# Turned weight passes, two megabytes of the second expert in free buffers, and a reordered selection, in a hybrid S5/mLSTM/MoE step

## What was changed

Two megabytes of expert 1's gate matrix (the first half of its rows) are loaded into four free places (`AHEAD`), behind the first loads of expert 0's gate. Expert 1 reads them there, and slot 0 gets expert 2 in the first pass: the loop of transfers carries slot 0 one expert further than the other slots. On TensorE the ranks are followed by expert 0's bias rows, its gather and then the counts; VectorE makes `sel` directly behind the ranks and the count table later. The sum of `b_down` is scattered from four row groups of `yb`. The last pass is taken out of the loop, and the last 64 tokens of the final norm are folded onto 128 partitions.

```diff
+        AHEAD = [[ahead[:, 0:512], ahead[:, 512:D]], [BT_row[:, 0:512], BT_row[:, 512:D]],
+                 [zz(D, 512), zz(D + 512, 512)], [rows[:, 0:512], att[:, 0:512]]]
...
             for s in (0, 2):
                 load_first(s)
...
+            sp.wait_ge(rows_out, 16)
+            for i, dst in enumerate((ahead[:, :], BT_row, zz(D, D))):
+                sp.dma_start(dst, wexp[0][1, 0, :, i, :]).then_inc(ahead_full, 16)
+            for hf in range(2):
+                sp.dma_start(AHEAD[3][hf], wexp[0][1, 0, :, 3, 512 * hf:512 * hf + 512]).then_inc(ahead_full, 16)
             sp.wait_ge(out_done, 5)
             for s in (8, 10):
                 load_first(s)
-            def load_pass(e, n):
-                for s in range(0, RING, 2):
-                    wait_read(sp, s, n)
-                    sp.dma_start(w4(s), wexp[s // 4][bass.ds(e, 1), s % 4 // 2].rearrange("a p i n -> (a p) i n")).then_inc(slot_full[s], 16)
-
-            with sp.Fori(1, NE) as p:
-                load_pass(p, p)
+
+            def load_slot(s, e, n, beyond=0):
+                wait_read(sp, s, n)
+                sp.dma_start(w4(s), wexp[s // 4][beyond:][bass.ds(e, 1), s % 4 // 2].rearrange("a p i n -> (a p) i n")).then_inc(slot_full[s], 16)
+
+            with sp.Fori(0, NE - 2) as p:
+                load_slot(0, p, p + 1, 2)
+                for s in range(2, RING, 2):
+                    load_slot(s, p, p + 1, 1)
+            for s in range(2, RING, 2):
+                load_slot(s, NE - 1, NE - 1)
...
+            pe.wait_ge(bt_full, 96)
+            bias_rows(1)
             pe.wait_ge(xn_ready, 2 * TT)
-            gather(1, 0)
+            gather(1, 0, sel_first)
+            counts()
             gather_T(0)
...
             def project(n, s0, srcT, dst, done, biased):
                 for k in range(KD):
                     s = s0 + k // 2
-                    if k % 4 == 0:
-                        pe.wait_ge(slot_full[s], n * 16 + 16 * (USED0[s] + 1))
+                    from_ahead = n is SECOND and s0 == 0 and k < 4
+                    if from_ahead and k == 0:
+                        pe.wait_ge(ahead_full, 16 * 5)
+                    elif k % 4 == 0:
+                        loads = USED0[s] + (0 if s == 0 and n is not FIRST else 1)
+                        pe.wait_ge(slot_full[s], n * 16 + 16 * loads)
...
-                    if k % 4 == 3:
+                    if k % 4 == 3 and not from_ahead:
                         last.then_inc(pair_free[s // 4] if k < KD - 1 else done, 1)
...
+            gate_up(NE - 2, NE - 1, NR - 1)
+            gather(NR, 1)
+            hidden_T(NE - 2)
+            gather_T(NE - 1)
+            scatter_last(NR - 1)
+            down(NE - 2)
+            gate_up(NE - 1, NE)
...
+            finish(extra)
```

More of the change, by code:

```diff
@@ L37 @@
 EPS = 1e-6
+BIAS = 0
+FIRST, SECOND = 0, 1
 WARM = 10
@@ L47 @@
 for _name, _n in (("ident", P), ("ones", P), ("triu", P), ("slot", SLOTS), ("tloc", NT), ("amask", 448),
-                  ("seqm", NB), ("seq4", NB // 2), ("gsum", 36), ("half", 2), ("par", 2), ("npar", 2), ("imask", NI), ("start", NT),
+                  ("seqm", NB), ("seq4", NB // 2), ("gsum", 36), ("pair", P), ("half", 2), ("par", 2), ("npar", 2), ("imask", NI), ("start", NT),
                   ("hot", NE + 2), ("pidx", 1), ("halfpi", 1)):
@@ L77, in hybrid_step @@
         small = sb("small", [P, 1280])
+        ahead = sb("ahead", [P, D])
         cnt_i = sb("cnt_i", [1, 1 + EXTRA], I32)
@@ L194, in hybrid_step @@
         gfin = ring[:, 8 * SW:8 * SW + D]
+        gfold = ring[:, 8 * SW + D:8 * SW + D + 512]
         p_tok = zz(5632, TT * 256).rearrange("p (t d) -> p t d", t=TT)
@@ L258, in hybrid_step @@
         shifted = sem("shifted")
-        folded, unfolded = sem("folded"), sem("unfolded")
+        folded, sel_first = sem("folded"), sem("sel_first")
         rs_ready = sem("rs_ready")
+        ahead_full = sem("ahead_full")
+        half_cleared = sem("half_cleared")
+        pair_done = sem("pair_done")
         wpj_full = sem("wpj_full")
@@ L294, in hybrid_step @@
         GLU_BANK = [6, 5, 0, 1]
-        PJ_BANK = [3, 0, 1, 3, 6, 7]
+        PJ_BANK = [3, 4, 1, 3, 6, 7]
         MID = NR // 2
         BU_BANK = [3, 4, 5, 6]
+        BIAS_BANK = [6, 7, 3, 4, 6]
         def z_bank(n):
@@ L377, in _ @@
             sp.wait_ge(zeroed, 7)
-            sp.dma_start(yb[0:NE, :], t["b_down"][0]).then_inc(bt_full, 16)
+            for m in range(4):
+                sp.dma_start(yb[NE * m:NE * m + NE, :], t["b_down"][0]).then_inc(bt_full, 16)
             sp.wait_ge(z_done, ZT)
@@ L405, in _ @@
                     e = sp.value_load(cnt_i[0:1, bass.ds(q + 1, 1)], min_val=0, max_val=NE - 1)
-                    load_pass(e, q + NE)
+                    load_slot(0, e, q + (NE - 1))
+                    for s in range(2, RING, 2):
+                        load_slot(s, e, q + NE)
             for s in (0, 2):
-                wait_read(sp, s, extra + NE)
+                wait_read(sp, s, extra + (NE - 1 if s == 0 else NE))
                 sp.dma_start(w4(s), t["w_ple_gate"][0, 256 * s:256 * s + 512].rearrange("(p i) n -> p i n", i=4)).then_inc(slot_full[s], 16)
             wait_read(sp, 8, extra + NE)
-            sp.dma_start(gfin, t["g_final"].rearrange("(a n) -> a n", a=1).to_broadcast([P, D])).then_inc(gfin_full, 16)
+            gf = t["g_final"].rearrange("(a n) -> a n", a=1)
+            sp.dma_start(gfin, gf.to_broadcast([P, D])).then_inc(gfin_full, 16)
+            for hf in range(2):
+                sp.dma_start(gfold[64 * hf:64 * hf + 64, :], gf[:, 512 * hf:512 * hf + 512].to_broadcast([64, 512])).then_inc(gfin_full, 16)
             yp = o["yp"][0].rearrange("(t p) d -> t p d", p=P)
-            for n in range(4):
+            for n in range(2):
                 sp.wait_ge(out_ready, n + 1)
[L416 to L420, removed]
+                sp.dma_start(yp[n], acc[:, n, :]).then_inc(stored, 16)
+            sp.wait_ge(out_ready, 3)
+            for hf in range(2):
+                sp.dma_start(o["ys"].rearrange("b l d -> (b l) d")[:, 512 * hf:512 * hf + 512], acc[64 * hf:64 * hf + 64, 2, 0:512]).then_inc(stored, 16)
             sp.wait_ge(stored, 16 * (H + 4))
@@ L517, in _ @@
             ms_(selw.rearrange("p t a s -> p (t a s)"), 0.0).then_inc(zeroed, 1)
+            pool.wait_ge(zeroed, 10)
+            ms_(mtop[64:128, 2, :], 1.0).then_inc(zeroed, 1)
         @block.scalar
@@ L714, in pj_evac @@
                 act.wait_ge(pj_done, n + 1)
-                a(pproj[n // 2][0:w, (n % 2) * 512:(n % 2) * 512 + 512], bank[PJ_BANK[n]][0:w, :], ACT.Copy).then_inc(pj_ready, 1)
+                if n == 5:
+                    a(pproj[2][64:128, 0:512], bank[PJ_BANK[n]][0:64, :], ACT.Copy).then_inc(pj_ready, 1)
+                else:
+                    a(pproj[n // 2][0:w, (n % 2) * 512:(n % 2) * 512 + 512], bank[PJ_BANK[n]][0:w, :], ACT.Copy).then_inc(pj_ready, 1)
             pj_evac(0)
@@ L727, in _ @@
             act.wait_ge(rl_done, TT)
-            act.wait_ge(bt_full, 48)
+            act.wait_ge(bt_full, 96)
             act.sem_inc(y_ready, 1)
@@ L754, in _ @@
                 pair_act(p)
-            for n in range(3, 6):
+            for n in range(2, 6):
                 pj_evac(n)
-            with act.Fori(MID, NR) as p:
+            with act.Fori(MID, NR - 1) as p:
                 pair_act(p)
@@ L760, in _ @@
             extra = act.value_load(cnt_i[0:1, 0:1], min_val=0, max_val=EXTRA)
+            experts_act(NE - 2)
+            gather_act(NE - 1)
+            down_act(NE - 2)
+            y_act(NE - 2, 0)
+            experts_act(NE - 1)
             with act.If(extra > 0):
                 with act.Fori(0, extra) as q:
-                    gather_act(q + (NE + 1))
+                    down_act(q + (NE - 1))
+                    y_act(q + (NE - 1), 1)
+                    gather_act(q + NE)
                     experts_act(q + NE)
-                    down_act(q + NE)
-                    y_act(q + NE, 0)
+            down_act(extra + (NE - 1))
+            y_act(extra + (NE - 1), 1)
             for tt in range(TT):
@@ L784, in _ @@
                 sqrt(3, tt)
+            a(ssq[0:1, 3:4], m09[0:1, 0:1], ACT.Sigmoid).then_inc(table_in, 1)
             act.wait_ge(gt_done, 5)
-            for hf in range(2):
-                a(x3[0:64, 2, 512 * hf:512 * hf + 512], bank[4][64 * hf:64 * hf + 64, :], ACT.Sigmoid).then_inc(gt_sig, 1)
+            act.wait_ge(table_in, 1)
+            a(x3[:, 2, 0:512], bank[4][:, :], ACT.Sigmoid).then_inc(gt_sig, 1)
             a(ssq[0:1, 3:4], m09[0:1, 0:1], ACT.Sqrt).then_inc(table_in, 1)
[L789 to L792, removed]
+            act.wait_ge(fin_h, 5)
+            a(x3[:, 2, 0:512], acc[:, 2, 0:512], ACT.Square, accum_out=ssq2[:, 0:1]).then_inc(sq_half, 1)
             sqrt(3, 2)
@@ L1091, in _ @@
             dve.wait_ge(res_full, 32)
-            dve.wait_ge(zeroed, 10)
+            dve.wait_ge(zeroed, 11)
```

(213 more changed lines are left out.)

9 lines of the change are left out of this document (4 added, 5 removed).

## The computation

```python
def moe_ffn(x, ...):                       # 320 tokens, D = 1024, 32 experts, top 4
    logits = (xt @ w_router + b_router).astype(jnp.float32)
    top_val, top_idx = lax.top_k(logits, TOP_K)
    top_w = jax.nn.softmax(top_val, axis=-1)
    ...
    g = xb @ w_gate[e] + b_gate[e]         # three 1024 x 1024 matrices for each expert
    u = xb @ w_up[e] + b_up[e]
    g = jnp.minimum(g, SWIGLU_LIMIT)
    u = jnp.clip(u, -SWIGLU_LIMIT, SWIGLU_LIMIT)
    return (g * jax.nn.sigmoid(SWIGLU_ALPHA * g) * (u + 1.0)) @ w_down[e] + b_down[e]

h = h + (merged @ w_out[i]).astype(h.dtype)
h = h + moe_ffn(rmsnorm(h, g_ffn[i]), ...)
gate = jax.nn.sigmoid(rmsnorm(h, g_ple[i]) @ w_ple_gate[i])
h = h + gate * (p[i] @ w_ple_proj[i])
y = rmsnorm(h, g_final)
```

## The kernel as it stood

| what | us |
|---|---|
| median of 3 runs | 1312.78 (1312.44 to 1313.81) |
| profiled execution, its own time | 1316.49 |
| its span in the trace | 1314.6 |
| TensorE busy | 1279.0 (97%) |
| VectorE busy | 412.1 (31%) |
| ScalarE busy | 244.0 (19%) |
| all 16 DMA engines, mean over the span | 342 GB/s, 449.83 MB |

### Profiler output for the unedited kernel

How to read it: one execution, slowest core, us unless ns; L and a number is a source line. 1 busy time by engine, 2 the same in 40 slices (tenths; PEclk the granted TensorE clock), 3 DMA queues, 4 the chain that set the end, 5 groups by cost and what they waited for, 6 DMA issues and landing times.

```text
span 1314.6 us, 14227 instructions
## 1 busy us (share of the span) xinstructions
PE 1279.0 (97%) x5751; PEld 541.5 (41%) x5751; DVE 412.1 (31%) x675; ACT 244.0 (19%) x434; POOL 41.8 (3%) x65
## 2 busy tenths in 40 slices
PE   8999999999999999999999999999999999999986
PEld 6666667755333333333333333333333333333332
DVE  5699944425212222121122212122121212112224
ACT  4456341112010111101011111101001010100123
POOL 3011310010000000000000000000000000000000
PEclk9999999999999999999999999999999999999998
DMA  9343454293899999999999999999999999999931
GB/s 287 121 127 98 123 170 118 67 383 137 312 429 429 429 429 427 429 429 428 429 428 430 427 428 429 427 429 427 428 429 428 429 428 430 427 428 429 428 137 41
DMA packets 62508, 449.83 MB, mean 342 GB/s; under 512 B 5257, under 2 KB 32813, under 8 KB 37649
## 3 DMA queue, kind: packets, MB, share of 16 engines
q1 hardware_dynamic: 60992, 446.59, 82.8%
q0 software_dynamic: 1488, 2.87, 1.0%
HBM read 445.59 MB, written 3.85 MB: 342 GB/s over the span
## 4 chain that ended last, share of the span: by engine, by line
PE 78%; DMA 11%; DVE 7%; ACT 1%; issue 1%; SPq 0%; DVEq 0%; ACTq 0%
PE bank L1669 43%; DMA ring<-in_w_up 11%; PE bank L1343 7%; PE bank L1637 5%; PE bank L1680 5%; PE bank L1451 3%; PE bank L1579 3%; PE bank L1758 2%; PE bank L1694 2%; PE bank L1644 2%; PE bank L1703 1%; PE bank L1685 1%; PE bank L1471 1%; PE bank L1609 1%; DVE ring L945 1%
## 5 line engine op out<-in xcount | busy, mean ns | idle before, releaser
L1669 PE MATMUL bank<-ring,hnT 128*64 128x512 f32 x3072 | 678.7, 595 | 6.9 <-DMA ring<-in_w_up 6.9
L1669 PEld LDWEIGHTS bank<-ring,hnT 128*64 128x64 f32 x3072 | 213.4, 137 | 453.9 <-issue 432.5
L1343 PE MATMUL bank<-hnT,ring 128*128 128x320 f32 x576 | 168.2, 443 | 1.2 <-DVE hnT L821 1.2
L1212 DVE TENSOR_SCALAR zT<-bank 128x512 f32<-128x512 f32 x32 | 22.1, 692 | 426.2 <-PE bank L1669 426.2
L1343 PEld LDWEIGHTS bank<-hnT,ring 128*128 128x128 f32 x576 | 106.4, 192 | 46.6 <-issue 5.6
L1637 PE MATMUL bank<-xkv,zT 128*64 128x512 f32 x396 | 90.6, 592 | 0.6 <-DVE zT L1150 0.6
L1216 DVE TENSOR_SCALAR zT<-bank 128x512 f32<-128x512 f32 x32 | 22.1, 691 | 209.0 <-PE bank L1669 209.0
L743 ACT ACTIVATE att<-bank 64x512 f32<-64x512 f32 x64 | 37.8, 591 | 250.1 <-PE bank L1669 249.3
L709 ACT ACTIVATE hnT<-bank 128x512 f32<-128x512 f32 x33 | 19.7, 597 | 333.2 <-PE bank L1637 333.2
L1228 DVE TENSOR_TENSOR zT<-zT,bank 128x512 f32<-128x512 f32 x85 | 58.5, 688 | 70.7 <-PE bank L1685 44.8
L1680 PE MATMUL bank<-att,zT 128*128 128x512 f32 x136 | 66.1, 618 | 1.3 <-ACT att L743 1.3
(11 more groups left out here) (379 smaller groups left out, 817.4 us busy)
## 6 DMA issues: line engine op xcount, KB each, us to landing
ring<-in_w_up SPq DMA_DIRECT2D x64, 2048.0 KB, 22.0
ring<-in_w_gate SPq DMA_DIRECT2D x64, 2048.0 KB, 21.2
ring<-in_w_down SPq DMA_DIRECT2D x64, 2048.0 KB, 20.1
ring<-in_w_in SPq DMA_DIRECT2D x18, 1024.0 KB, 5.9
ring<-in_w_out SPq DMA_DIRECT2D x4, 1024.0 KB, 10.0
ring<-in_w_ple_gate SPq DMA_DIRECT2D x2, 2048.0 KB, 23.5
ring<-in_w_ssm_up SPq DMA_DIRECT2D x2, 1024.0 KB, 4.9
ring<-in_state_ml_c SPq DMA_DIRECT2D x4, 512.0 KB, 6.0
```

Source lines behind the costliest of these rows:

```text
L1343: last = mm_(bank[z_bank(n)][:, 0:NT], wz[:, k, half * P:half * P + P], hn3[:, k, :], start=k == 0, stop=k == KD - 1)
L1669: last = mm_(dst[64 * hf:64 * hf + 64, :], srcT[:, (k % 4) * P + 64 * (k // 4):(k % 4) * P + 64 * (k // 4) + 64], w3(s, 2, D)[:, k % 2, 51 ...
```

## Forecast, written ahead of the run

Loads were taken to bound the kernel, nearly balanced with TensorE's work. Expert 2 at 382 us plus 15 times 44.2 and 14 times 40.9 gives about 1617 us, then 80 more: 1695 us predicted, likely 1645 to 1738.

## Measured

The edit cost 33.6% of the run time.

The changed kernel takes 1754.96 us (median of 4 runs, 1754.12 to 1755.79) against 1313.3 us before: a ratio of 1.3364, 95% interval 1.3342 to 1.3385, or 441.7 us more. The prediction had the direction and the mechanism; its time, 1695 us, is 60 us too small, and the result lies outside its range.

The account below looks back on a forecast made before the run.

Parts of the forecast that it names:

- the direction: Whole kernel: slower after the change, given a chance of 0.96, against 0.03 for faster and 0.01 for within 0.2%.
- the mechanism: SyncE's turned loop: slots 2 to 10 issue only after half a gate is read, so experts 2 to 30 each stop.
- the size of one wait: After half a gate in experts 2 to 30: about 11.7 us until two queued 2 MB loads from an idle queue land.
- the half clock: Behind the wait in the even expert of a pair: 1.7 us lost, as after the short stop at 1263 us.
- odd experts lose next to nothing by the clock: Odd expert of a pair: waits 11.7 us and 2.8 us more for w_up, with no half-clock loss counted.
- The sum again: From expert 2 at 382 us, 15 times 44.2 and 14 times 40.9 reach expert 31 about 1617 us; 80 follow.
- the shorter stream: Weight loads: moving 2 MB ahead takes 4.9 us out of the stream.
- the earlier first expert: Before expert 0: ranks, selection and bias rows bring the first expert some 3.4 us forward.
- the tail: End of the kernel: the changed tail loses some 2 us of its time.
- 1303 us in all if the stream stayed full: Other side: pair_free[0] wait met an expert earlier, stream full, all three gains remain: 1303 us; faster given 0.03.

## Looking back

### Why the prediction was right in kind and 60 us short

**The mechanism held.** The forecast was that the turned loop makes each of experts 2 to 30 stop behind half a gate until two transfers have landed. The trace shows 29 such waits, 371.0 us together. With SyncE's order put right and every other part of the change kept, the kernel takes 1304.02 us; with the turned order alone put into the kernel before, it takes 1773.48 us, 459.7 us more. The main cause of the 441.7 us is therefore the order of issue: SyncE first waits until an expert has read slot 0, to refill it for the expert after, and only then issues the other transfers that the same expert needs next. So of a coming expert only slot 0 is still loaded ahead.

**Step that failed: the size of one wait, put at 11.7 us.** It was read from loads of 2 MB that started on an idle queue in the kernel before: 9.8 us for 4.2 MB at 429 GB/s, which leaves 1.9 us for the start. The 29 waits average 12.8 us. The chain of the changed kernel shows what comes on top: SyncE takes 0.7 us (382.71 to 383.39 for expert 2) to get both transfers out, and from there to the landing it is 11.9 to 12.35 us. 1.1 us too few, 29 times, is 32 us.

The Trainium skill ("DMA: Bandwidth & Descriptors", "Anatomy of one DMA — SWDGE (gpsimd) path") gives about 2.0 us and bytes over 436 GB/s for one transfer on the software path; an estimate by that for 4.2 MB is 11.6 us. The 11.9 to 12.35 us measured here, on SyncE's hardware queue and for two transfers, are longer.

**Step mis-sized: the half clock, put at 1.7 us for an even expert.** In an even expert the scatter of the pair before comes between gate and up; in an odd one TensorE goes straight on to `w_up` and waits for it. The 1.7 us were read from a stop of 2.4 us near the end of the kernel before, where the clock fell only 1 us after work had resumed and was at half for some 3.5 us (half of that is lost). In the long waits the clock has fallen already when work resumes, and in expert 2 it stays at half for the first 5.1 us of it. In even experts the 16 matmuls behind the wait take 5.6 to 6.6 us, 6.3 on average, in place of 3.65. An even expert loses some 2.65 us, about 1 us more than forecast, 15 times: some 14 us. With useless matmuls filling the waits, the clock stayed at 0.997 and the kernel took 1716.74 us, 38.2 us less, which is 2.5 us for each of 15 even experts. That odd experts lose next to nothing by the clock, as forecast, is borne out there too: their `w_up` transfers weren't there any sooner, and expert 3 took 42.4 us in place of 42.0.

**A term left out: the projection of the per-layer input in the middle of the experts.** The sum of 15 even and 14 odd experts leaves no room for it. It takes 8.2 us (999.31 to 1007.49 us, where expert 16 begins), one piece of it having been moved there from the head:

```profile
999.31 7.22 PE bank L1664 x16
...
1007.49 1.09 PE bank L1714 x8
```

**The sum again.** Forecast: expert 2 starts at 382 us, expert 31 at 1617, and 80 us follow, which is 1697 us, 2 over the time put down. Measured: 378.1, 1673.8 and 79.9. Expert 2 starts 3.9 us earlier than forecast, which hides a little of the rest. All of the gap lies between expert 2 and expert 31: 1295.7 us against 1235. An even expert takes 46.4 us on average against 44.2, an odd one 42.2 against 40.9; with the projection that is all of it. Of these 60 us the three items above, 32, 14 and 8 us, make up 54. For the rest there is an estimate only: a run of 32 matmuls takes 7.02 us, and broken in two by a wait at the full clock 3.61 and 3.65, so 0.24 us more, 29 times, or 7 us.

**What was right.** The gains were put at 4.9 us for the shorter stream, 3.4 us for the earlier first expert and some 2 us at the tail, 1303 us in all if the stream stayed full. With the order put right the trace shows 3.7, 4.6 and 3.7 us, and the time is 1304.02 us. That the total is this close is in part luck, as the errors of the three have both signs.

### What to carry to other kernels

Where one engine issues all transfers in order, write down the order in which its waits are met beside the order in which the data is read; a transfer whose buffer frees late must not stand in front of one that is needed sooner. Taking one buffer out of step with a rotating ring moves its place in the queue as well: after the shift, slot 0 belonged behind slots 2 to 10, and those few lines decided between 1755 and 1304 us. Where TensorE and the DMA are both nearly full, losing the load ahead costs much of their overlap: an expert went from 28.5 us (half a pair) to 42.2 or 46.4. In the even experts some 2.6 us of that is the half clock behind the wait.

### What the runs showed of the hardware that was not expected

- After the last matmul at 382.71 us, the granted clock was still 1.00 at 385 to 387 us and 0.57 in the mean from 387 to 389 us, so it fell to half soon after 387 us. When work resumed at 395.78 us it stayed at 0.50 to 400 us and was 0.53 from 400 to 401 us, so it rose at the end of that stretch, some 5.1 us after work went on. After the 2.4 us stop at the end of the kernel before (1262.90 to 1265.32 us) the clock fell only after work had resumed (0.73 in the mean from 1266 to 1267 us) and was back at about 1269.9 us, 4.5 us after work went on.
- Loads from an idle queue are not at 430 GB/s at once: 164 GB/s from 383 to 385 us and 344 from 385 to 387 us, then 434.
- In the long stream, with the order put right, one core reads 427 to 430 GB/s from HBM in nearly every slice. The Trainium skill ("DMA: Bandwidth & Descriptors", "Where 436 GB/s comes from") says that HBM binds such transfers at about 358 GB/s for a core, and in the same place gives 425 GB/s measured for 16 MB. The trace of this kernel, which uses one core, agrees with the 425 and is well above the 358.
